# Attention in a decoder block: weights times values placed one unit sooner, behind the next head's scores

**Profiler page.** How to read it: one execution, slowest core, us unless ns; L and a number is a source line. 1 busy time by engine, 2 the same in 40 slices (tenths; PEclk the granted TensorE clock), 3 DMA queues, 4 the chain that set the end, 5 groups by cost and what they waited for, 6 DMA issues and landing times.

```text
span 1998.7 us, 25559 instructions
## 1 busy us (share of the span) xinstructions
PE 1994.0 (100%) x9050; PEld 1658.2 (83%) x9050; DVE 1291.5 (65%) x1509; ACT 1118.5 (56%) x1284; POOL 192.7 (10%) x191
## 2 busy tenths in 40 slices
PE   9999999999999999999999999999999999999999
PEld 8888888888888888888888888888888888888887
DVE  5777777777887666666675665656555555654564
ACT  6666666667776454556764444555445435534542
POOL 2110120112222111110000000010000000000000
PEclk9999999999999999999999999999999999999999
DMA  7777887889997666566896667767667766766764
GB/s 247 209 200 200 217 202 201 222 230 237 247 245 210 195 195 189 189 194 185 233 240 203 202 207 237 205 190 227 203 190 208 224 192 193 234 196 186 215 222 162
DMA packets 330351, 418.99 MB, mean 210 GB/s; under 512 B 145152, under 2 KB 145600, under 8 KB 330000
## 3 DMA queue, kind: packets, MB, share of 16 engines
q1 hardware_dynamic: 329344, 414.71, 72.1%
q10 hardware_dynamic: 448, 2.24, 0.3%
q0 software_dynamic: 464, 0.77, 0.2%
HBM read 382.46 MB, written 2.16 MB: 192 GB/s over the span
## 4 chain that ended last, share of the span: by engine, by line
PE 97%; issue 2%; DMA 0%; DVE 0%; ACT 0%; POOL 0%; DVEq 0%; SPq 0%; POOLq 0%; ACTq 0%
PE ps L670 31%; PE ps L672 31%; PE ps L671 31%; PE ps L848 1%; DMA k_tiles<-qk_half 0%; PE ps L618 0%; PE ps L836 0%; PE ps L682 0%; POOL rqk L2175 0%; PE ps L859 0%; PE ps L744 0%; PE ps L721 0%; DVE wlo L1499 0%; ACT whi L971 0%; PE ps L642 0%
## 5 line engine op out<-in xcount | busy, mean ns | idle before, releaser
L1499 DVE TENSOR_TENSOR wlo<-raw,whi 128x1024 fp32r<-128x1024 f32 x703 | 882.7, 1262 | 608.5 <-ACT whi L971 606.4
L971 ACT ACTIVATE whi<-raw 128x1024 fp32r<-128x1024 f32 x703 | 738.7, 1057 | 639.9 <-PE ps L672 622.5
L670 PE MATMUL ps<-whi,xT_hi 128*128 128x512 f32 x1268 | 497.0, 392 | 0.0
L672 PE MATMUL ps<-whi,xT_lo 128*128 128x512 f32 x1268 | 493.8, 389 | 0.0
L671 PE MATMUL ps<-wlo,xT_hi 128*128 128x512 f32 x1268 | 493.5, 389 | 0.0
L672 PEld LDWEIGHTS ps<-whi,xT_lo 128*128 128x128 f32 x1268 | 238.0, 188 | 50.1
L671 PEld LDWEIGHTS ps<-wlo,xT_hi 128*128 128x128 f32 x1268 | 238.2, 188 | 47.9
L670 PEld LDWEIGHTS ps<-whi,xT_hi 128*128 128x128 f32 x1268 | 238.1, 188 | 47.9 <-issue 0.2
L670 PE MATMUL ps<-whi,fT_hi 128*128 128x512 f32 x512 | 199.3, 389 | 0.0
L670 PE MATMUL ps<-whi,hT_hi 128*128 128x512 f32 x512 | 199.3, 389 | 0.0
L671 PE MATMUL ps<-wlo,fT_hi 128*128 128x512 f32 x512 | 199.2, 389 | 0.0
(11 more groups left out here) (287 smaller groups left out, 1980.4 us busy)
## 6 DMA issues: line engine op xcount, KB each, us to landing
raw<-in_w_in SPq DMA_DIRECT2D x319, 512.0 KB, 4.4
raw<-in_w_up SPq DMA_DIRECT2D x128, 512.0 KB, 4.2
raw<-in_w_down SPq DMA_DIRECT2D x128, 512.0 KB, 4.3
raw<-in_w_ssm_out SPq DMA_DIRECT2D x64, 512.0 KB, 4.1
raw<-in_w_attn_out SPq DMA_DIRECT2D x32, 512.0 KB, 4.3
raw<-in_w_out SPq DMA_DIRECT2D x32, 512.0 KB, 4.2
arow<-arows SPq DMA_DIRECT2D x16, 512.0 KB, 5.0
x_in<-in_x SPq DMA_DIRECT2D x4, 512.0 KB, 8.2
```

Source lines behind the costliest of these rows:

```text
L670: mm(dst, xh, whi[sl][:, kk, :], start=(s == 0 and kk == 0), stop=False)
L672: last = mm(dst, xl, whi[sl][:, kk, :], start=False, stop=(s == US - 1 and kk == UK - 1))
L971: A(whi[s % SLOTS][:, :, :], raw[s % SLOTS][:, :, :], ACT.Copy).then_inc(hi_ready, 1)
L1499: V.tensor_tensor(wlo[s % SLOTS][:, :, :], raw[s % SLOTS][:, :, :], fp(whi[s % SLOTS][:, :, :]), ALU.subtract).then_inc(lo_ready, 1)
```

**Starting point.**

| what | value |
|---|---|
| time, median of 3 runs | 2000.01 us (1999.85 to 2000.61) |
| the profiled execution's own time, and its span | 2000.4 us, 1998.7 us |
| PE busy | 1994.0 us (100% of the span) |
| DVE, ACT busy | 1291.5 us (65%), 1118.5 us (56%) |
| chain that ended last | PE 97%, issue 2% |
| TensorE's granted clock | full speed in all 40 slices |
| PEld waiting for `p_lo` before weights times values | 0.8 us in total, 3 times |
| PE waiting for `k` (L1082) before a group's first scores | 0.3 us in total, once |
| DMA transposes of weights, issue to landing | 4.0 / 4.8 / 6.0 us (min, median, max of 16) |
| last head: copy out of `p_tiles`; first matmul of weights times values | 357.64 us, after 0.27 us of waiting for the DMA; 360.23 us |
| one unit of 12 matmuls | 2.72 us (12 x 0.227 us) |

**Reference program.**

```python
proj = rms_norm(h, mix_norm_w) @ w_in
q, k, v, z, xbc, dt_raw, gate_logits = split(proj)
q, k = rms_norm per head
s_own = einsum('bhqd,bhkd->bhqk', qc, ko) * scale - slopes * dist   # causal
p = softmax(s_own)
attn = einsum('bhqk,bhkd->bhqd', p, vo)
ssm = mamba2_branch(z, xbc, dt_raw, ...)
h = h + (g_attn * (attn @ w_attn_out) + g_ssm * (ssm @ w_ssm_out)) @ w_out
h = h + square(relu(rms_norm(h) @ w_up)) @ w_down
```

**Change tried.** Three places: TensorE's `at_pv` moves from step 5hh+7 to 5hh+6, where, for the first three heads of a group, the scores of the next head stand, and it comes behind them. VectorE's `p_join` and ScalarE's `p_round` move from step 5hh+6 to 5hh+5; `at_hi` and `at_lo` (which take the product out of PSUM) move from 5hh+8 to 5hh+7. The fourth head's `at_pv` stands alone in step 21, and its `p_join` and `p_round` are now in step 20, put there ahead of `q_join` (VectorE) and `k_halve` (ScalarE). `p_halve` and SyncE's DMA issues stay where they are.

```diff
@@ TensorE
                 for hh in range(4):
                     put(5 * hh + 1, at_scores(n0 + hh, hh))
-                    put(5 * hh + 7, at_pv(n0 + hh, hh, g))
+                for hh in range(4):
+                    put(5 * hh + 6, at_pv(n0 + hh, hh, g))
                 return a
@@ ScalarE
                 for hh in range(4):
                     put(5 * hh + 3, p_halve(n0 + hh))
-                    put(5 * hh + 6, p_round(n0 + hh))
+                    put(5 * hh + 5, p_round(n0 + hh))
                 for hh in range(4):
                     put(5 * hh + 2, at_exp(n0 + hh))
-                    put(5 * hh + 8, at_hi(n0 + hh))
+                    put(5 * hh + 7, at_hi(n0 + hh))
@@ VectorE
                 for hh in range(4):
-                    put(5 * hh + 6, p_join(n0 + hh))
+                    put(5 * hh + 5, p_join(n0 + hh))
                 for hh in range(4):
                     put(5 * hh + 1, at_bias(n0 + hh, hh))
                     put(5 * hh + 2, at_norm(n0 + hh))
-                    put(5 * hh + 8, at_lo(n0 + hh))
+                    put(5 * hh + 7, at_lo(n0 + hh))
```

**Outcome.** The edit hardly moved the run time (+0.32%).

| what | before | after |
|---|---|---|
| time, median of 7 runs | 2000.32 us (1999.85 to 2002.01) | 2006.75 us (2004.69 to 2007.41) |
| ratio, with its 95% interval | | 1.0032 (1.0022 to 1.0041) |
| span of the profiled execution | 1998.7 us | 2003.0 us |
| PE busy | 1994.0 us | 1994.1 us |
| chain that ended last | PE 97%, issue 2% | PE 92%, DVE 3%, DMA 2%, ACT 1% |

A forecast was written before the change was run, and what follows sets the result against it. TensorE, busy for the whole span, was taken to bound the kernel: 2000.0 + 2.9 (products) + 5.0 (k) - 1.2 (saving) = 2006.7 us. Predicted was 2006.5 us, 8 times in 10 between 2001.5 and 2011.

The forecast's parts named there:

- Fourth heads' products start late: 2.9 us.: TensorE before each group's fourth product: holes of 0.4, 0.6, 0.2 and 1.7 us waiting for `p_lo`, together 2.9 us.
- The next group's k comes late: 5.0 us.: ScalarE's `p_round` wait delays `k_halve`; next groups' scores wait 2.7, 1.0 and 1.3 us, together 5.0 us.
- Three waits of 0.3 us go: a saving of 1.2 us with cheaper transitions.: TensorE's three `p_lo` waits at third heads (0.8 us in the table) should go; 1.2 us of saving allowed.
- The rival: ScalarE and VectorE slack keeps k ready; only the fourth head's hole costs: 2000.5 us, 1998.8 if holes close; within 0.2%: 0.28.

**Why the prediction was right, and where it was wrong.**

**Main cause.** The change brought the weights-times-values product of a group's fourth head, and the joining of its turned softmax weights, one step forward, but not the DMA transpose that must land before the joining. For head 7, the second group's fourth, that transpose is issued at 213.71 us and holds VectorE's copy until 217.9 us, and TensorE stands still from 217.98, where its stream would have gone on, to 219.51 us. Through ScalarE's program order the same late weights hold up the next group's k, so that the next scores wait too. In the changed kernel's trace 4.8 us of gaps are new, against 4.3 us of longer span. Moved alone, the fourth head cost 4.2 us; with all heads moved and only the fourth heads' transposes issued one load sooner, the kernel was 2.6 us over the kernel before (ratio 1.0014) where the change as made was 6.4 us over (1.0032), each against the kernel before in its own set of runs.

**The time and the direction were right.** 2006.5 us was predicted for 2006.75. The direction and both places of the cost were foreseen, but the closeness of the number is luck: the prediction's parts come to 6.7 us and the trace's to 4.8, since the waits for k were put 3.7 us too high, the waits for products 0.6 us too low and a saving of 1.2 us was taken that was not there. Some 2 us of the median that no trace shows then made the sums meet.

**"Fourth heads' products start late: 2.9 us."** Right in cause, near in size: the gaps add up to 3.5 us, but as 0.81, 1.53, 0.40 and 0.75 us where 0.4, 0.6, 0.2 and 1.7 were expected. The prediction took the transpose's issue as fixed. It stayed at its place in SyncE's order, but slipped in time, in the second group from 211.60 to 213.71 us, 1.3 us more than TensorE itself was behind by then (0.8 us: the fourth head's scores started at 203.10 us, before at 202.32). The reason is the third head, which the prediction passed as harmless: its rounding in step 15 now stands ahead of ScalarE's copies of k out of PSUM and waits for turned weights, 3.80 us in that group, while before the copies ran in that time. With the first three heads moved and the fourth left alone, two gaps (1.3 us) stood before fourth heads' products and the kernel was 1.5 us over; with the third head back as well they were gone. In the last group the third head worked the other way: the transpose went out 9.7 us behind the fourth head's scores instead of 10.6, and the gap was 0.75 us. With the fourth head alone moved it was 1.7 us, as the prediction had it, and the first three were about 0.2 us each.

**"The next group's k comes late: 5.0 us."** Right in cause, wrong in size: this is the term that was mis-sized. 2.7, 1.0 and 1.3 us were expected in the three groups, and the waits before the next scores rose by 0.4, 0.6 and 0.4 us, 1.3 us together (0.5 to 1.8). The prediction let `k_halve`, ScalarE's halving of k, begin 3.4 us later and k's last copy end 2.4 us later, and took off a gap of 0.6 us by which TensorE itself would come later. Counted from the fourth head's scores, the halving did begin 3.4, 4.1 and 2.9 us later, but the last copy ended only 1.2, 2.6 and 1.5 us later. In the first group the second of the two k transposes went out 3.3 us later, but the pair landed 3.5 and 4.5 us after issue where it had taken 5.9 and 7.0, so k was joined only 0.8 us later. The two transposes before, and then after:

```profile
k_tiles<-qk_half SPq DMA_TRANSPOSE x2, 6.5
k_tiles<-qk_half SPq DMA_TRANSPOSE x2, 4.0
```

In the second group k was as late as forecast, but the gap before the product was 1.5 us and not 0.6. A TensorE that has stood still for the product comes later to the scores, and then waits less for k. With the join sooner and the product in its old place, where nothing is to be taken off, the gaps before the three groups' scores were 4.7 us, 4.2 more than before.

**"Three waits of 0.3 us go: a saving of 1.2 us with cheaper transitions."** Wrong. The 0.8 us were idle time of the weight loader, which runs ahead of the matmuls (134.32 us for a load whose matmul starts at 134.54); the matmuls' own starts were 0.25 us apart there, where 0.227 is usual, so 0.02 us each was to be had. And one place instead of two saves next to nothing: from one head's scores to the next were 14.80 us before (101.86 to 116.66) and 14.79 after (101.56 to 116.35).

**The rival**, slack that absorbs the k delay so that the loss is under a microsecond, did not hold: all three gaps before scores are in the trace.

Two rules of the Trainium skill bear on this. "PSUM — Partial Sum Buffer", in the section on engine and sequencer instructions, says that ScalarE, VectorE and GpSimd run their queues strictly first in, first out. The trace agrees: ScalarE idles 4.78 us at the fourth head's rounding while `k_halve` stands behind it, whose input was ready at 215.96 us; with the fourth head's rounding put behind it, and its join behind q's on VectorE, the gaps before scores fell from 1.8 to 0.3 us. "DMA: Bandwidth & Descriptors", in its anatomy of one DMA, gives a fixed cost of some 2 us plus bytes over 436 GB/s for a DMA issued from GpSimd; for the 196 KB of a head's weights (128 by 768 elements of 2 bytes) that would make an estimate of 2.5 us. The transposes here, issued from SyncE beside the weight loads, took 4.0 to 6.1 us in the changed kernel, and with 2.5 us VectorE's 0.8 us of waiting at the join would not be there; the measurement decides.

**What stays open.** The changed kernel's median lies 2 us over the run that was profiled; its runs range over 2.7 us. The excess of a typical run was not seen in a trace. With the fourth heads' transposes issued sooner the median is still 2.6 us over, while its trace, of a run 0.2 us over, shows only 1.2 us of such gaps, where the kernel before has 0.5. And moving the first two heads only cost 1.0 us with an interval that includes none.

**What to carry to other kernels.**

Moving a consumer forward is worth something only if its whole chain moves; look first at when the transfer in the middle is issued and lands, and move the issue with it. Before an operation that waits goes one place forward in an engine's program, list what now stands behind it: here the wait itself was on ScalarE, busy 56% of the span, but k's halving and k's copies out of PSUM stood behind it. Delays that reach the same engine at successive places are not to be added; the second is counted from where the first has left the engine. And an idle weight loader is not an idle TensorE.

**What the runs showed of the hardware.**

The DMA transpose of the same k tiles, at the same place of the program, took 5.9 and 7.0 us from issue to landing before and 3.5 and 4.5 us when it went out about 3 us later, between other loads. Landing times of one and the same transpose thus differ by 2.5 us, nearly the 2.7 us of a unit, and a schedule that leaves less room than that can cost time at some places and not at others. The transposes of the fourth heads' weights took 4.2 us each in the changed kernel, and 2.7 to 3.8 us when issued one load sooner. That the neighbours in the queues make the difference was not tested.

The spread from run to run is not explained either. The changed kernel's seven runs ranged over 2.7 us, six of the seven before lay within 0.8 us; but beside the experiments 33 runs of the kernel before ranged over 2.3 us, and with the fourth head alone moved, which puts the same landing on TensorE's path, eleven runs ranged over 1.6 us.
